# Up projection of a hybrid decoder step: weight sums move from GpSimd to VectorE, first convolution taps to ScalarE

### What does this kernel compute?

```python
    h = x + mix @ w_out
    up = rmsnorm(h, norm_ffn_g) @ ffn_up            # 2048 -> 2 * 5632
    up, new_hist_ffn = causal_dwconv(up, hist_ffn, ffn_conv_w)
    ga_f, gv_f = jnp.split(up, 2, axis=-1)
    out = h + (jax.nn.silu(ga_f) * gv_f) @ ffn_down

def causal_dwconv(x, hist, w):                      # K = 3 taps here
    xx = jnp.concatenate([hist.astype(x.dtype), x], axis=1)
    out = xx[:, 0:T] * w[0]
    for i in range(1, K):
        out = out + xx[:, i:i + T] * w[i]
    return out, xx[:, T:]
```

### What does the change do?

The four weight sums of a pair move from GpSimd to VectorE. They stand in DVE's order between the low parts, sums 1 to 3 of pair n+1 during the last three products of pair n. The first tap (k = 0) of both rows moves from VectorE to ScalarE as a new function `first_tap`. GpSimd keeps the histories and the tails; the tails of the two rows are now two steps with waits of their own (`tails_of(n, q)`), and the histories of pair n+1 come after the tails of pair n. The two `memset`s of the first columns of `fx` move to VectorE. The SiLU now stands after `high_w(7n+6)`, no longer before it. A semaphore that only signalled an early buffer (`a_free`) is replaced by one that is raised at the same place.

```diff
@@ ScalarE
+            def first_tap(n, q):
+                e.wait_ge(up_hist, 2 * n + 2 - q)
+                e.wait_ge(m_sum, sum_after(("c12", "c21")[q], n))
+                if q == 0:
+                    e.wait_ge(m_copy, copy_after("c11", n))
+                if n >= 1:
+                    e.wait_ge(up_act, n)
+                e.activation(facc[q], fx[q][:, 0:ROW3 - 2], ACT.Copy, scale=fw[:, 2 * n + q, 0:1]).then_inc(up_first, 1)
...
             for n in range(1, PAIRS):
                 high_w(7 * n + 1)
+                first_tap(n - 1, 1)
                 high_w(7 * n + 2)
                 p1_copy(n)
                 high_w(7 * n + 3)
-                high_w(7 * n + 4)
-                high_w(7 * n + 5)
+                first_tap(n - 1, 0)
+                for r in (4, 5, 6):
+                    high_w(7 * n + r)
                 silu(n - 1)
-                high_w(7 * n + 6)
                 c11_copy(n)
@@ VectorE
             low_w(0)
+            for s in (1, 2, 3):
+                weight_sum(0, s)
             low_w(1)
             h_sum(i, 1)
...
             def tap(n, q, k):
...
+                if k == 1:
+                    e.wait_ge(up_first, 2 * n + 2 - q)
                 else:
+                    e.wait_ge(up_conv, later_after(n, q, 1))
...
             for n in range(1, PAIRS):
                 low_w(7 * n + 1)
                 c12(n - 1)
+                low_w(7 * n + 2)
                 tap(n - 1, 1, 1)
-                low_w(7 * n + 2)
-                tap(n - 1, 1, 2)
-                tap(n - 1, 0, 0)
+                weight_sum(n, 4)
                 low_w(7 * n + 3)
                 add_u2(n)
-                tap(n - 1, 0, 1)
+                tap(n - 1, 1, 2)
                 low_w(7 * n + 4)
                 add_u3(n)
+                tap(n - 1, 0, 1)
                 tap(n - 1, 0, 2)
                 low_w(7 * n + 5)
                 c22(n)
+                if n + 1 < PAIRS:
+                    weight_sum(n + 1, 1)
                 low_w(7 * n + 6)
                 gated(n - 1)
                 if n + 1 < PAIRS:
+                    weight_sum(n + 1, 2)
                     low_w(7 * n + 7)
                 c21(n)
-                tap(n, 1, 0)
+                if n + 1 < PAIRS:
+                    weight_sum(n + 1, 3)
@@ GpSimd
-            for n in range(PAIRS):
-                if n > 0:
-                    tails_of(n - 1)
-                weight_sum(n, 4)
-                history(n, 1)
-                if n + 1 < PAIRS:
-                    weight_sum(n + 1, 1)
-                history(n, 0)
-                if n + 1 < PAIRS:
-                    weight_sum(n + 1, 2)
-                    weight_sum(n + 1, 3)
-            tails_of(PAIRS - 1)
+            for n in range(PAIRS):
+                for q in (1, 0):
+                    history(n, q)
+                for q in (1, 0):
+                    tails_of(n, q)
```

### What does the profiler show before the change?

The page is one execution under the profiler, slowest core; times in us unless marked ns, Lnnn a source line. Parts: engine busy times, 40 slices in busy tenths (PEclk is TensorE's granted clock), DMA queues, the critical chain, the costliest instruction groups (busy, mean ns, idle before and its releaser), DMA issues.

```text
span 2940.8 us, 50566 instructions
## 1 busy us (share of the span) xinstructions
PE 2765.7 (94%) x20801; PEld 2681.9 (91%) x20801; DVE 1767.4 (60%) x2252; ACT 940.4 (32%) x1415; POOL 938.5 (32%) x637
## 2 busy tenths in 40 slices
PE   4999999999997899996799999999999989999999
PEld 4999999999886678995799999999999989999999
DVE  4345422225542652446999999999999973333322
ACT  3123233233143442223433333333333332222211
POOL 3000000002122010115677777777777730000000
PEclk8999999999897997997899999999999999999999
DMA  4523222232124003451233333233233262323223
GB/s 147 166 88 102 87 75 86 80 128 89 60 70 140 1 15 111 129 163 41 87 107 107 103 112 104 101 113 110 101 111 109 103 237 84 130 85 129 88 89 120
DMA packets 111374, 302.26 MB, mean 103 GB/s; under 512 B 13474, under 2 KB 36642, under 8 KB 108490
## 3 DMA queue, kind: packets, MB, share of 16 engines
q1 hardware_dynamic: 97490, 265.77, 27.2%
q10 hardware_dynamic: 13608, 33.67, 3.8%
q0 software_dynamic: 144, 1.11, 0.1%
HBM read 266.66 MB, written 38.04 MB: 104 GB/s over the span
## 4 chain that ended last, share of the span: by engine, by line
PE 40%; DVE 6%; issue 3%; DMA 1%; ACT 0%; DVEq 0%; SPq 0%; ACTq 0%
PE ps L758 40%; DVE arena L2407 4%; DVE u_lo L2327 2%; DMA arena<-in_w_dn 0%; DVE arena L2399 0%; DVE arena L2408 0%; DMA act_spill<-arena 0%; DVE act_lo L2467 0%; DVE u_lo L2473 0%; ACT u_hi L1842 0%; DVE arena L2396 0%; DVEq L2325 0%; DVE arena L2363 0%; ACT u_hi L1765 0%; SPq L737 0%
## 5 line engine op out<-in xcount | busy, mean ns | idle before, releaser
L758 PE MATMUL ps<-comb_hi,u_hi 128*128 128x272 f32 x2464 | 641.9, 292 | 30.3 <-POOL comb_lo L2645 23.2
L758 PE MATMUL ps<-comb_lo,u_hi 128*128 128x272 f32 x2464 | 637.9, 290 | 0.0
L2629 POOL TENSOR_TENSOR arena<-arena 128x1024 f32<-128x1024 f32 x176 | 515.9, 2942 | 0.0
L758 PEld LDWEIGHTS ps<-comb_hi,u_hi 128*128 128x128 f32 x2464 | 467.3, 190 | 37.6 <-POOL comb_lo L2645 24.7
L1875 DVE TENSOR_TENSOR w_lo<-w_whole,w_hi 128x1024 fp32r<-128x1024 f32 x146 | 182.6, 1253 | 513.7 <-ACT w_hi L1376 513.3
L758 PE MATMUL ps<-x_hi,w_hi 128*128 128x256 f32 (+1 forms) x2080 | 440.4, 293 | 39.3 <-DVE w_lo L1875 33.6
L758 PEld LDWEIGHTS ps<-comb_lo,u_hi 128*128 128x128 f32 x2464 | 469.2, 190 | 0.0
L1765 ACT ACTIVATE u_hi<-arena 128x1024 fp32r<-128x1024 f32 x308 | 321.4, 1057 | 456.4 <-PE ps L758 449.8
L2327 DVE TENSOR_TENSOR u_lo<-arena,u_hi 128x1024 fp32r<-128x1024 f32 x308 | 451.1, 1465 | 8.8 <-ACT u_hi L1765 2.7
L758 PE MATMUL ps<-x_lo,w_hi 128*128 128x256 f32 (+1 forms) x2080 | 432.2, 289 | 0.0
L758 PE MATMUL ps<-x_hi,w_lo 128*128 128x256 f32 (+1 forms) x2080 | 432.2, 289 | 0.0
(11 more groups left out here) (245 smaller groups left out, 3335.1 us busy)
## 6 DMA issues: line engine op xcount, KB each, us to landing
arena<-in_w_up SPq DMA_DIRECT2D x176, 512.0 KB, 4.3
w_whole<-in_w_proj SPq DMA_DIRECT2D x96, 512.0 KB, 3.6
arena<-in_w_dn SPq DMA_DIRECT2D x64, 384.0 KB, 3.0
arena<-in_w_dn SPq DMA_DIRECT2D x64, 320.0 KB, 2.8
w_whole<-in_w_o SPq DMA_DIRECT2D x32, 512.0 KB, 3.9
act_spill<-arena ACTq DMA_DIRECT2D x44, 272.0 KB, 2.1
arena<-act_spill SPq DMA_DIRECT2D x4, 2992.0 KB, 10.7
w_whole<-in_w1c SPq DMA_DIRECT2D x16, 512.0 KB, 3.3
```

The source lines that it names most:

```text
L758: return e.matmul(out, lhsT, rhs, start=start, stop=stop, skip_group_check=True)
L2629: e.tensor_tensor(out, a, b, op).then_inc(w_sum, 1)
```

### What were the times without the change?

| | |
|---|---|
| median of 3 runs | 2935.74 us (2932.64 to 2940.49) |
| profiled execution, its own time | 2942.57 us |
| its span, first to last instruction | 2940.8 us |
| output projection ends, up projection's first products | about 1360 us |
| up projection in steady state | about 1440 to 2393 us |
| down projection | about 2420 us to the end |
| PE busy | 2765.7 us, 94% |
| DVE, ACT, POOL busy | 60%, 32%, 32% |

### What did the forecast say?

DVE, without slack and waiting inside its operations beside POOL's weight sums, was taken to stall PE in the up projection. Gains of 46, 2 to 3 and 0.5 us made 49, giving 2886 us; range 2880 to 2892 (77 in 100), wider 2878 to 2906.

### Did it help?

Faster: a run takes 1.6% less time than it did.

The changed kernel takes 2890.23 us in the median of 4 runs (2883.2 to 2892.28), before takes 2934.47, now with a fourth run (2932.64 to 2940.49): a ratio of 0.9844, 95% interval 0.9824 to 0.9864. A later set of five runs on one chip gave 2885.88 against 2940.68, 0.9818 (0.9803 to 0.9834). The profiled executions have spans of 2940.8 and 2890.5 us, 50.3 us apart. The forecast was 2886 us, 49 us of gain; the two pairs of medians are 44.2 and 54.8 us apart.

The account below looks back on a forecast made before the run.

Parts of the forecast that it names:

- What bounds the kernel, and what a pair costs: Up projection: DVE has no slack and PE waits; without the stall a pair takes 21.10 us, 1.15 us less.
- VectorE's sum: DVE's work per pair in the up projection: 22.06 - 7.5 - 0.84 + 4.56 = 18.3 us, against PE's 21.1.
- First taps on ScalarE: Per pair, DVE loses 0.84 us and ACT gains two scaled copies of 0.75 us, 1.5 us, in idle time.
- Rival (a): Up projection: POOL's six copies a pair hold the port and DVE becomes the bound; +73 us, some 3009; 4 in 100.
- Rival (b): Up projection: one wait a pair of 0.3 to 0.8 us remains; gain 12 to 35 us, 2900 to 2924; 13 in 100.
- The closest of the new waits: In DVE's order, `gated(n-1)` waits for the SiLU, which ends 0.7 us into a slot where `gated` comes at 1.2.
- (c): Up projection: a late sum on DVE delays ACT's high part and PE waits there; time stays at 2936; 4 in 100.
- (d): The granted clock falls when PE has no gaps; each us at 1.2 GHz costs half a us; 2 in 100.
- The total: Whole kernel: 40 pairs 46 us, two earlier stalls 2 to 3, last taps 0.5; 49 us of gain, 2886 us.
- the stretch up to pair 1: Three sums at the end of the output projection, sum 4 of pair 0 and two memsets: nothing, at most +1.
- the way out of the last pair: After the last pair, the last taps beside ScalarE were to give 0.5 us.
- one term of the sum: Conversion from profiled execution to median of runs: the median 6.83 us lower, so 2893.6 becomes 2886.7.

Follow-up runs that it names:

- The first experiment: The changed kernel with the two first taps of a pair back on VectorE, the weight sums staying there: 2884.85 us against 2941.67 before, 0.982.
- the run with four additions: The changed kernel with four useless 128x864 additions more per pair on GpSimd: 2970.8 us in one run, a pair of 23.073 us.

### Why was the prediction right?

**What bounds the kernel, and what a pair costs.** Right. A pair is 21.093 us, 21.10 was forecast; the gain is 1.16 us a pair where 1.15 was taken between 0.75 and 1.2. The reading of 3.02 us a product from the difference of two lines of the chain was good enough.

**VectorE's sum.** 18.3 us was forecast, 18.43 are measured in one pair. The weight sum was put at 1.14 us and takes 1.16 from start to start and 1.22 in duration, and none of the waits within operations is left (`low_w` takes 1228 ns at most in this kernel, a sum 1225).

**First taps on ScalarE.** The price was right: 747 ns, forecast 0.75.

```profile
L1801 ACT ACTIVATE arena<-arena 128x560 f32<-128x560 f32 x88 | 65.8, 747 | 4.0 <-DVE arena L2426 2.6 <-issue 1.3
```

The forecast booked them as slack of DVE and not as time of the path. The first experiment confirms it: back on VectorE they cost nothing. What the forecast didn't say is that the same two taps alone would have brought two thirds of the gain (0.77 of 1.16 us), and one sum alone 94% of it. It laid out the whole change and never asked how much of it was needed.

**Rival (a), POOL's copies hold DVE.** It falls. 176 later taps stay at or below 804 ns with six copies a pair beside them. The Trainium skill's rule on the shared ports, whoever starts first keeps them for the whole instruction ("SBUF — State Buffer", section "Who interferes with whom"), agrees with the trace of the run with four additions: one of them runs from 1802.41 to 1804.03 us, `low_w` is issued at 1802.73 and ends at 1805.11, 1.08 us after it, nearly its undisturbed length. On average DVE paid (599.07 / 600 x 23.07 - 18.43) / 4 = 1.15 us of an addition's 1.62. The rule as I had turned it against this change fails on size: a copy that doesn't wait takes 0.2 us.

**Rival (b), a wait remains.** It falls: PE has no gap from 1440 to 2335 us. The closest of the new waits, `gated` for the SiLU, was missed once in the first two pairs, by 0.8 us, and DVE's slack took it up. The waits from 1440 to 1480 us and ACT's timeline there:

```profile
DVE arena L2447 <- ACT arena L1792: 0.8, 1, 0.8
```

```profile
1450.89 1.06 ACT L1769 ACTIVATE u_hi<-arena 128x1024 fp32r<-128x1024 f32 x1 [1.95 <-PE ps L762]
1451.97 1.28 ACT L1792 ACT_TABLE_LOAD   x1
1453.26 0.67 ACT L1792 ACTIVATE arena<-arena 128x560 f32<-128x560 f32 x1
```

A load of the function table, 1.28 us, stands ahead of that SiLU (line 1792). The SiLU of the next pair, at 1472.95, has none and makes nobody wait.

**Rivals (c) and (d).** No high part makes PE wait, and the granted clock is 1.00 throughout the stage.

**The total.** The steady state gave 48.7 us where 42 pairs had been put at 48 to 49. Two small terms were too low: the stretch up to pair 1 had been put at no gain, where pair 0 became 1.5 us shorter, and the way out of the last pair at 0.5 us of gain, where it was 1.5; the changed kernel's second profile has both again. For the profiled execution the forecast was 2893.6 us, and 2892.28 were measured. The measured median lies 4.2 us above the forecast in the first set, mostly because one term of the sum doesn't carry over: the profiled execution was 6.83 us longer than the median before the change and 2.05 us longer after it. In the second set the median lies 0.1 us below the forecast, which is luck, as the kernel before took 2940.68 us there and the gain was 54.8 us. Behind both stands the spread of single executions: the stretch before the up projection, which the change hardly touches, ended between 1359.8 and 1370.2 us in the profiles of this study, and the changed kernel's first profile has the 1370.2.

Not settled: which of the many waits in the first 1360 us makes that spread of 10 us was not tried.

### What carries over to other kernels?

When an operation of VectorE has two durations, 0.8 and 2.6 us, look at what GpSimd runs at the same moment: two engines that take turns have to be added up as one, and this one sum compared with the engine that should set the pace. As long as that engine waits, nearly every microsecond taken from either side comes off the time, whichever it is; once it no longer waits, nothing more does, so the smallest move that gets there is enough. The sum needs a margin: here TensorE began to wait when it came within 0.7 us of TensorE's own time. GpSimd took 2.3 us for an elementwise operation that VectorE does in 1.16, so moving it to the "full" engine made that engine emptier, from 22.0 to 19.2 us a pair.

### What I had not expected

A VectorE that is busy 596 of 600 us cost TensorE almost nothing (a pair of 21.160 us with one sum moved): its busy time counts the waiting inside its operations. And four additions that nobody reads, 1.62 us each on GpSimd, cost 1.98 us a pair, more than the whole of what the change had gained.
